# A hybrid decoder block on eight cores: a sixth chunk of x turned on chip, transposes in pairs over two PSUM banks, and shape constants made on GpSimd

## The chip, the cores and the metric

The kernel runs as one program on 8 cores of one Trainium2 chip. Each core computes 64 of the 512 tokens, and the cores exchange nothing. The time is the device time of the slowest core in microseconds; the median of 3 runs before the change is 512.49 us (511.64 to 512.6).

## What is computed

One layer, float32, D_MODEL 2048, 512 tokens, 8 + 8 heads of 128:

```
h = rms_norm(x, g_mix)
q_a, k_a, v_a, z_a, q_b, k_b, v_b, z_b, g_a, g_b = split(h @ w_in)
y_a = moba_attention(q_a, k_a, v_a, rel_bias) * silu(z_a)
y_b = retention(q_b, k_b, v_b) * silu(z_b)       # rotated q, k; decay gamma^(i-j)
merged = sigmoid(g_a) * (y_a @ w_a) + sigmoid(g_b) * (y_b @ w_b)
x = x + merged @ w_out
x = x + sigmoid(rms_norm(x, g_ple) @ w_ple_gate) * (p @ w_ple_proj)
return rms_norm(x, g_final)
```

## The kernel before

Every core reads all weights once, as 292 blocks of 128 x 1024 floats (512 KB), in one stream on SyncE's (SP's) DMA queue. In the same queue stand 8 blocks of x with channels on the partitions ("xT", all tokens), 3 blocks of x with tokens on the partitions ("xn"), and some small constants. A block lands in a slot of SBUF; SP waits before each issue (L740) until TensorE, or a split, has emptied the slot that the block is to take.

A planner written in plain Python (`Plan`, `make_plan`) writes one list of entries at build time. Each engine walks that list and does its part of each entry; SP walks nearly the same order (`queue_order`). The planner keeps two clocks of its own, `plan.pe` and `plan.dma`, and `fill` lets TensorE take the next "own" block only while `plan.dma` is at least `LEAD` behind `plan.pe`. Nothing of these clocks is measured; they only fix an order.

The kinds of entries, in the order of time:

- "own": a block of a weight against the core's 64 tokens, four matmuls in two column groups (L798, L799). 132 of them (the projections of h, and p) come before the context steps; the rest are the tail from about 396 us on. `RESERVE` keeps 14 of them for the stretch in which the softmax is worked out.
- "keys": retention's keys for all tokens, in three passes of split numbers (high x high, low x high, high x low: L788 to L790), two halves of 8 blocks, to about 178 us.
- "fold": for each of 16 channel tiles, the key weights of MoBA folded into the queries (L867); "scores_a": after two folds, the scores against x (L788 to L790 on 128 x 512 and smaller), 8 of them, to about 292 us.
- "x_turn": x with tokens on the partitions is needed by the context steps. For the first `TURNED` = 5 chunks (of 8) it isn't loaded but turned by TensorE from the split x in SBUF: per chunk 4 rounds of 4 transposes each (L955), high and low parts of two channel tiles. All rounds go through one PSUM bank, 3; ScalarE copies a high part out (L1202), VectorE a low part (L1416), and each round waits for the copy of the round before. The rounds stand one by one between folds and own blocks. Chunks 5, 6 and 7 come by DMA as "xn" blocks and are split by ScalarE and VectorE (L1093, L1283).
- "ctx" and "val": from about 308 to 395 us, 16 context steps (L788 to L790) and 32 blocks of value weights (L921). Two context steps free two slots in which x lay, and four value blocks free four slots; a context step itself takes no block from the stream.

Constants, all loaded through SP's queue before the change: `g_cols` (L744, the two gains), `eyes` (L746: the identity, a matrix `join` of four 64 x 64 identities, and log gamma), `halves_sb` (L747), `turn_sb` (L756: cos and sin of the rotation for 128 rows and 512 positions, of which the lower 64 rows repeat the upper ones, for sin with the other sign), `turn_own` (L757), and `gap` (L759: query position minus key position, or 1e38 where the key is not seen). ScalarE makes the decay from `gap` (L1109), and GpSimd, whose only work this is, scales it (L782).

Of the kernel before, what the change touches and what calls it, by code (L numbers as in the profile page):

```python
# [54 lines left out]
TURN_BANK, SCORE_BANK, FOLD_BANK, MEAN_BANK, X_BANK = 6, 7, 5, 2, 3  # L55
# [6 lines left out]
TURNED = 5  # L62
# [11 lines left out]
LEAD = 6.0  # L74
# [84 lines left out]
def make_plan():  # L159
# [6 lines left out]
    for k in range(CHUNKS):  # L166
# [65 lines left out]
    def x_turn(c, *rounds):  # L232
        if 0 <= c < TURNED:
            for i in rounds:
                step("x_turn", c, i)

    for c in range(CHUNKS):
        fold(2 * c)
        x_turn(c - 2, 0)
        fill(most=2, least=1)  # L240
        fold(2 * c + 1)
        x_turn(c - 2, 1)
        fill(most=2, least=1)
        x_turn(c - 2, 2)
        fill(most=1)
        x_turn(c - 2, 3)
        fill(least=1)
        if c:
            step("scores_a", c - 1)
    fill(least=1)  # L250
    x_turn(CHUNKS - 2, 0)
# [5 lines left out]
    plan.keep, n = 0, 0  # L257
    turns = [(c, i) for c in range(CHUNKS - 2, TURNED) for i in range(4) if (c, i) != (CHUNKS - 2, 0)]
    while turns or ("p_a", TT - 1) not in plan.entries:
        plan.own_step()  # L260
        n += 1
        if n % 2 == 0 and turns:
            step("x_turn", *turns.pop(0))
# [153 lines left out]
def shape_constants(core):  # L417
# [19 lines left out]
    diff = pos[:, None] - np.arange(S)[None, :]  # L437
    gap = np.tile(np.where(diff >= 0, diff, BIG).astype(f), (2, 1))
    log_gamma = np.repeat(np.log(gamma).astype(f).reshape(PAIRS, 2).T, OWN, axis=0)

    eye, own = np.eye(P, dtype=f), np.eye(OWN, dtype=f)
    turn = np.stack([cos, sin], axis=1)
    eyes = np.concatenate([eye, np.tile(own, (2, 2)), log_gamma], axis=1)
    halves = np.repeat(np.eye(2, dtype=f), OWN, axis=1)
    return {"c_onehot": onehot, "c_mask": mask, "c_turn": turn, "c_turn_own": np.ascontiguousarray(turn[:, :, pos]),
            "c_gap": gap, "c_eyes": eyes, "c_halves": halves}


def hybrid_block(nc, w_stream, x_t, x_n, x_tok, p_own, gains, g_final, rel_bias, c_onehot, c_mask, c_turn, c_turn_own,
                 c_gap, c_eyes, c_halves, out):  # L450
# [93 lines left out]
    x_junk = overlay(decay_at, 8 * KIB)("x_junk", [P, 2, CH])  # L544

    p_sb, _ = place("p_sb", [P, 2, OWN])
    eyes, _ = place("eyes", [P, 2 * P + PAIRS])
    ident, join, log_gamma = eyes[:, 0:P], eyes[:, P:2 * P], eyes[:, 2 * P:]
    halves_sb, _ = place("halves_sb", [2, P])
    ones, _ = place("ones", [P, P])  # L550
    g_cols, _ = place("g_cols", [P, 2, KT])
    gmix_col, gple_col = g_cols[:, 0, :], g_cols[:, 1, :]
# [23 lines left out]
    with ExitStack() as ctx:  # L576
# [3 lines left out]
        x_bank = bank[X_BANK]  # L580
# [9 lines left out]
        eyes_landed, bias_in_landed, turn_landed = sem("eyes_landed"), sem("bias_in_landed"), sem("turn_landed")  # L590
        gap_landed, table_landed, rows_landed = sem("gap_landed"), sem("table_landed"), sem("rows_landed")
        decay_made, rows_spread = sem("decay_made"), sem("rows_spread")
        p_landed = sem("p_landed")
# [109 lines left out]
        def _(sp):  # L703
# [24 lines left out]
            for e in QUEUE:  # L728
# [12 lines left out]
                elif kind == "load":  # L741
                    what = e[1]
                    if what == "gains":
                        sp.dma_start(g_cols[:, :, :], gains).then_inc(gains_landed, 16)  # L744
                    elif what == "eyes":
                        sp.dma_start(eyes[:, :], c_eyes).then_inc(eyes_landed, 16)  # L746
                        sp.dma_start(halves_sb[:, :], c_halves).then_inc(eyes_landed, 16)  # L747
# [7 lines left out]
                    elif what == "turn":  # L755
                        sp.dma_start(turn_sb[:, :, :], c_turn).then_inc(turn_landed, 16)  # L756
# [826 lines left out]
```

## Time and profile before

| what | value |
|---|---|
| median of 3 runs | 512.49 us |
| profiled execution, device time | 513.85 us |
| its span on the slowest core (core 0) | 512.1 us |
| spans of the other cores | 508.5 to 509.6 us |
| TensorE busy | 473.4 us (92%) |
| VectorE, ScalarE, GpSimd busy | 116.7, 121.9, 11.2 us |
| moved by DMA | 161.82 MB, mean 316 GB/s |

A busy TensorE is not one at its peak: the ends of its matmuls are modelled. The DMA line of the page is the mean busy share of the core's 16 DMA engines in 40 slices of the span; MB are millions of bytes, and KB in the DMA issues are 1024 bytes.

### The profile page before, as it was taken

The page shows a single profiled execution, that of the slowest core. Times are in us where ns is not written, and L with a number is a line of the kernel's source. Part 1 is how long each engine was busy: PE and PEld are TensorE (multiplying, and loading weights), DVE is VectorE, ACT ScalarE, POOL GpSimd, SP SyncE. Part 2 cuts the span into 40 slices and gives each one's busy share as a digit, 9 for nine tenths or more (in the row PEclk, how much of TensorE's full clock was granted, in tenths as well). Part 3 has the DMA queues.
Part 4 walks back from the last instruction along what each step waited for, and adds up shares of the span by engine and source line. Part 5 has one row for each costly group of instructions (what it writes and reads, how often), then busy time and mean ns, then how long its engine had stood idle before and what let it go on. Part 6 is the DMA issues. An engine that isn't in the chain of part 4 may idle for free.

```text
span 512.1 us, 7173 instructions; the slowest of 8 cores (508.5 to 512.1 us)
## 1 busy us (share of the span) xinstructions
PE 473.4 (92%) x3050; PEld 279.6 (55%) x3050; DVE 116.7 (23%) x195; ACT 121.9 (24%) x209; POOL 11.2 (2%) x12
## 2 busy tenths in 40 slices
PE   0999999999999987999999999999999999998775
PEld 0856573645565534566665827888887333332222
DVE  2357404712110151312111270000000111020012
ACT  3445517112110140212111042122423100011013
POOL 0000000350000000000000000000000000000000
PEclk9999999999999998999999999999999999998988
DMA  8999999999999999999999999999999999999991
GB/s 219 323 318 328 323 328 335 310 332 327 321 325 326 336 313 337 324 321 332 327 326 321 317 308 338 330 325 310 330 332 328 323 328 341 319 324 337 337 306 54
DMA packets 45351, 161.82 MB, mean 316 GB/s; under 512 B 5332, under 2 KB 5718, under 8 KB 45320
## 3 DMA queue, kind: packets, MB, share of 16 engines
q1 hardware_dynamic: 45160, 161.09, 96.5%
q8 instruction: 24, 0.39, 0.3%
q10 hardware_dynamic: 160, 0.28, 0.1%
q14 instruction: 7, 0.06, 0.1%
HBM read 160.81 MB, written 0.54 MB: 315 GB/s over the span
## 4 chain that ended last, share of the span: by engine, by line
PE 71%; DMA 24%; DVE 1%; ACT 1%; issue 1%; SPq 1%; ACTq 0%; DVEq 0%
PE bank L798 27%; DMA raw<-in_w_stream 22%; PE bank L788 11%; PE bank L789 10%; PE bank L790 10%; PE bank L921 6%; PE bank L867 2%; PE bank L955 2%; DMA g_cols<-in_gains 1%; PE bank L991 1%; SPq L740 1%; PE bank L928 1%; PE bank L799 0%; PE bank L997 0%; ACT x_sq L1099 0%
## 5 line engine op out<-in xcount | busy, mean ns | idle before, releaser
L798 PE MATMUL bank<-raw,h 128*64 128x512 f32 x256 | 120.7, 603 | 4.2 <-DMA raw<-in_w_stream 2.9
L799 PE MATMUL bank<-raw,h 128*64 128x512 f32 x256 | 120.7, 603 | 0.0
L798 PEld LDWEIGHTS bank<-raw,h 128*64 128x64 f32 x256 | 31.3, 136 | 63.6 <-issue 53.7
L788 PE MATMUL bank<-xT_hi,slot 128*128 128x512 f32 x128 | 53.1, 415 | 12.1 <-DVE slot L1283 12.1
L789 PE MATMUL bank<-xT_lo,slot 128*128 128x512 f32 x128 | 50.9, 398 | 0.0
L790 PE MATMUL bank<-xT_hi,slot 128*128 128x512 f32 x128 | 50.9, 398 | 0.0
L798 PE MATMUL bank<-raw,x_f 128*64 128x256 f32 (+1 forms) x96 | 36.0, 501 | 10.4 <-DMA raw<-in_w_stream 10.2
L788 PEld LDWEIGHTS bank<-xT_hi,slot 128*128 128x128 f32 x128 | 24.7, 193 | 27.6 <-issue 22.0
L799 PE MATMUL bank<-raw,x_f 128*64 128x256 f32 (+1 forms) x96 | 36.2, 502 | 0.0
L788 PE MATMUL bank<-weights,xn_hi 128*128 128x512 f32 x96 | 34.8, 363 | 1.0 <-issue 1.0
L789 PE MATMUL bank<-weights,xn_hi 128*128 128x512 f32 x96 | 34.2, 356 | 0.0
L790 PE MATMUL bank<-weights,xn_lo 128*128 128x512 f32 x96 | 34.0, 354 | 0.0
L799 PEld LDWEIGHTS bank<-raw,h 128*64 128x64 f32 x256 | 31.2, 136 | 0.0
L798 PEld LDWEIGHTS bank<-raw,x_f 128*64 128x64 f32 x96 | 12.0, 147 | 32.8 <-DMA raw<-in_w_stream 22.7
L921 PE MATMUL bank<-raw,ctx_sb 128*64 128x128 f32 x512 | 29.7, 274 | 0.0
L921 PEld LDWEIGHTS bank<-raw,ctx_sb 128*64 128x64 f32 x512 | 27.8, 137 | 1.1
L798 PE MATMUL bank<-raw,m_f 128*64 128x512 f32 x64 | 28.1, 594 | 0.0
L799 PE MATMUL bank<-raw,m_f 128*64 128x512 f32 x64 | 28.1, 594 | 0.0
L790 PEld LDWEIGHTS bank<-xT_hi,slot 128*128 128x128 f32 x128 | 24.6, 192 | 5.5
L789 PEld LDWEIGHTS bank<-xT_lo,slot 128*128 128x128 f32 x128 | 24.8, 194 | 5.0 <-issue 0.2
L1283 DVE TENSOR_TENSOR slot<-raw,slot 128x1024 fp32r<-128x1024 f32 x16 | 19.5, 1220 | 33.1 <-ACT slot L1093 32.9
L1093 ACT ACTIVATE slot<-raw 128x1024 fp32r<-128x1024 f32 x16 | 16.9, 1056 | 28.2 <-DMA raw<-in_w_stream 22.1
(163 smaller groups left out, 578.3 us busy)
## 6 DMA issues: line engine op xcount, KB each, us to landing
raw<-in_w_stream SPq DMA_DIRECT2D x292, 512.0 KB, 18.5
raw<-in_x_t SPq DMA_DIRECT2D x8, 512.0 KB, 17.3
raw<-in_x_n SPq DMA_DIRECT2D x3, 512.0 KB, 16.4
x_row<-in_x_tok SPq DMA_DIRECT2D x1, 512.0 KB, 7.8
turn_sb<-in_c_turn SPq DMA_DIRECT2D x1, 512.0 KB, 16.1
gap<-in_c_gap SPq DMA_DIRECT2D x1, 256.0 KB, 18.9
table<-bias_row SPq DMA_DIRECT2D x8, 32.0 KB, 11.4
out<-ple SPq DMA_DIRECT2D x1, 256.0 KB, 2.1
```

Source lines behind the costliest of these rows:

```text
L740: sp.dma_start(raw_of(s), src).then_inc(semaphore, 16)
L788: pe.matmul(acc, st_hi, mv_hi, start=first, stop=False)
L789: pe.matmul(acc, st_hi, mv_lo, start=False, stop=False)
L790: return pe.matmul(acc, st_lo, mv_hi, start=False, stop=last)
L798: pe.matmul(acc[0:OWN, :], st, left, start=first, stop=last)
L799: return pe.matmul(acc[OWN:P, :], st, right, start=first, stop=last)
L867: mm = pe.matmul(acc[w * OWN:(w + 1) * OWN, head * OWN:(head + 1) * OWN], part[:, head, w, :], q_a[:, head, :], start=head == 0, stop=head ...
L921: mm = pe.matmul(acc[w * OWN:(w + 1) * OWN, i * P:(i + 1) * P], part[:, head * OWN:(head + 1) * OWN], raw_of(s)[:, head * DH:(head + 1) * ...
L928: mm = pe.transpose(to[:, j * P:(j + 1) * P], row[:, j * P:(j + 1) * P], ident)
L955: mm = pe.transpose(x_bank[:, t * P:(t + 1) * P], x[:, t * P:(t + 1) * P], ident)
L1093: act.activation(hi, raw_of(s), COPY).then_inc(hi_ready, 1)
L1283: dve.tensor_tensor(lo, raw_of(s), hi.bitcast(F32), ALU.subtract).then_inc(lo_ready, 1)
```

## The change

Six chunks are turned rather than five, so one xn block (512 KB) is no longer loaded, and four rounds of transposes are added. The rounds go in pairs, a high part in bank 3 and the low part of the same tile in bank 7 (the bank of the retention scores, free by then); the pairs stand around the scores, none at the old places between folds. The identity and `join` are made by GpSimd with three affine selects from `ones`; log gamma and the core's positions travel with the gains in one load; `gap` is made by GpSimd with an iota and three elementwise operations, in two quarters of `decay` that aren't in use yet. cos and sin are loaded for 64 rows each, and ScalarE and VectorE write the other 64 (one operation each). `LEAD` goes from 6 to 8, and the times that the planner books for the small loads become smaller.

```diff
-TURN_BANK, SCORE_BANK, FOLD_BANK, MEAN_BANK, X_BANK = 6, 7, 5, 2, 3
+TURN_BANK, SCORE_BANK, FOLD_BANK, MEAN_BANK = 6, 7, 5, 2
+X_BANKS = 3, 7
-TURNED = 5
+TURNED = 6
+MIDDLE = 6
-LEAD = 6.0
+LEAD = 8.0
...
-            for name in ("gains", "eyes", "x_tok"):
+            for name in ("gains", "halves", "x_tok"):
-            plan.dma += 1.6
+            plan.dma += 1.3
...
-            plan.dma += 1.6
+            plan.dma += 0.9
         if k == 5:
-            plan.emit("load", "gap")
-            plan.dma += 0.8
+            job(0.0, "turn_spread")
...
+    pairs = [(c, half) for c in range(TURNED) for half in range(2)]
+
+    def turn_pair(scored):
+        if pairs and pairs[0][0] <= scored:
+            c, half = pairs.pop(0)
+            step("x_turn", c, 2 * half)
+            step("x_turn", c, 2 * half + 1)
 
     for c in range(CHUNKS):
         fold(2 * c)
-        x_turn(c - 2, 0)
         fill(most=2, least=1)
+        if c >= MIDDLE:
+            turn_pair(c - 2)
         fold(2 * c + 1)
-        x_turn(c - 2, 1)
         fill(most=2, least=1)
-        x_turn(c - 2, 2)
         fill(most=1)
-        x_turn(c - 2, 3)
         fill(least=1)
+        if c >= 3:
+            turn_pair(c - 2)
         if c:
             step("scores_a", c - 1)
+        if c >= 2:
+            turn_pair(c - 1)
     fill(least=1)
-    x_turn(CHUNKS - 2, 0)
+    turn_pair(CHUNKS - 2)
     step("scores_a", CHUNKS - 1)
...
-                        sp.dma_start(turn_sb[:, :, :], c_turn).then_inc(turn_landed, 16)
+                        sp.dma_start(turn_sb[0:P // 2, 0, :], c_turn[0]).then_inc(turn_landed, 16)
+                        sp.dma_start(turn_sb[P // 2:P, 1, :], c_turn[1]).then_inc(turn_landed, 16)
...
+            pool.wait_ge(consts_set, 2)
+            pool.affine_select(ident, ones[:, :], pattern=[[-1, P]], base=0, channel_multiplier=1, compare_op=ALU.is_equal,
+                               fill=0.0).then_inc(eyes_made, 1)
+            pool.wait_ge(eyes_made, 1)
+            for i, shift in enumerate((-OWN, OWN)):
+                pool.affine_select(join, join if i else ident, pattern=[[-1, P]], base=shift, channel_multiplier=1,
+                                   compare_op=ALU.not_equal, fill=1.0).then_inc(eyes_made, 1)
+                pool.wait_ge(eyes_made, 2 + i)
+            pool.iota(key_position, pattern=[[1, S]], base=0, channel_multiplier=0, allow_small_or_imprecise_dtypes=True
+                      ).then_inc(gap_made, 1)
+            pool.wait_ge(gains_landed, 16)
+            pool.wait_ge(gap_made, 1)
+            pool.tensor_scalar(gap[:, :], key_position, own_position, -1.0, ALU.subtract, ALU.mult).then_inc(gap_made, 1)
+            pool.wait_ge(gap_made, 2)
+            pool.tensor_scalar(unseen, gap[:, :], 0.0, BIG, ALU.is_lt, ALU.mult).then_inc(gap_made, 1)
+            pool.wait_ge(gap_made, 3)
+            pool.tensor_tensor(gap[:, :], gap[:, :], unseen, ALU.add).then_inc(gap_made, 1)
...
-                    if i % 2:
-                        pe.wait_ge(xn_hi_ready, ft + 1)
-                    elif ft:
-                        pe.wait_ge(xn_lo_ready, ft)
+                    if ft:
+                        pe.wait_ge(xn_lo_ready if i % 2 else xn_hi_ready, ft)
+                    elif i:
+                        pe.wait_ge(pB_lo_ready, PAIRS)
...
+                elif kind == "turn_spread":
+                    act.wait_ge(turn_landed, 48)
+                    act.activation(turn_sb[P // 2:P, 0, :], turn_sb[0:P // 2, 0, :], COPY).then_inc(cos_spread, 1)
...
+                elif kind == "turn_spread":
+                    dve.wait_ge(turn_landed, 48)
+                    dve.tensor_scalar(turn_sb[0:P // 2, 1, :], turn_sb[P // 2:P, 1, :], -1.0, None, ALU.mult).then_inc(sin_spread, 1)
```

## Rows read from the trace of the kernel before

**Rows 1.** The page: DMA share (tenths) and rate in 40 slices of the span.

```profile
DMA  8999999999999999999999999999999999999991
GB/s 219 323 318 328 323 328 335 310 332 327 321 325 326 336 313 337 324 321 332 327 326 321 317 308 338 330 325 310 330 332 328 323 328 341 319 324 337 337 306 54
```

**Rows 2.** Busy time by stretch: stretch, length, engines, TensorE clock, DMA share, GB/s.

```profile
8.00:496.00 488.00, 463.40 (x2982) 273.77 (x2984) 111.76 (x182) 115.75 (x197) 10.98 (x8) 0.99 1.00 325
400.00:448.00 48.00, 48.00 (x228) 16.53 (x226) 4.14 (x6) 1.79 (x3) 0.00 (x0) 1.00 1.00 329
```

**Rows 3.** The DMA issues: count, KB each, median us from issue to landing.

```profile
raw<-in_w_stream SPq DMA_DIRECT2D x292, 512.0 KB, 18.5
...
raw<-in_x_n SPq DMA_DIRECT2D x3, 512.0 KB, 16.4
...
turn_sb<-in_c_turn SPq DMA_DIRECT2D x1, 512.0 KB, 16.1
gap<-in_c_gap SPq DMA_DIRECT2D x1, 256.0 KB, 18.9
...
eyes<-in_c_eyes SPq DMA_DIRECT2D x1, 130.0 KB
```

**Rows 4.** The chain that ended last: start, us, what; two places.

```profile
177.71 20.49 DMA raw<-in_w_stream
...
441.89 23.08 DMA raw<-in_w_stream
```

**Rows 5.** SP's own waits, 320 to 360 us: total, times, longest.

```profile
SPq L740 <- PE bank L790: 26.6, 4, 6.8
```

**Rows 6.** From issue (L740) to landing, blocks issued in 292 to 294 us.

```profile
DMA to landing us min/median/max: 9.1/10.6/12.2
```

**Rows 7.** The same for 348 to 350 us.

```profile
DMA to landing us min/median/max: 10.1/11.1/11.6
```

**Rows 8.** Stretches of 2 us around the first low reserve (columns as in rows 2).

```profile
292.00:294.00 2.00, 2.00 (x14) 1.04 (x14) 1.31 (x4) 0.00 (x0) 0.00 (x0) 1.00 0.86 240
294.00:296.00 2.00, 2.00 (x12) 0.61 (x10) 1.93 (x5) 0.28 (x1) 0.00 (x0) 1.00 0.82 262
```

**Rows 9.** Stretches of 2 us at the end of the stream.

```profile
498.00:500.00 2.00, 2.00 (x18) 1.30 (x16) 0.00 (x0) 0.00 (x0) 0.00 (x0) 0.75 0.33 133
...
502.00:504.00 2.00, 1.83 (x16) 0.93 (x16) 0.82 (x2) 0.51 (x2) 0.00 (x0) 1.00 0.06 27
```

**Rows 10.** The chain around the transposes: two rounds, and the one long wait.

```profile
212.01 0.68 DVE weights L1405 x4
212.69 0.60 DVE qk_lo L1411
213.29 0.61 DVE xn_lo L1416
...
222.27 0.59 PE bank L955 x4
```

**Rows 11.** Stretches of 2 us in which TensorE waited, then ran slower.

```profile
196.00:198.00 2.00, 0.44 (x4) 0.00 (x0) 0.22 (x1) 0.00 (x0) 0.00 (x0) 1.00 1.07 320
198.00:200.00 2.00, 1.75 (x6) 0.69 (x8) 0.00 (x0) 0.00 (x0) 0.00 (x0) 0.66 0.96 354
200.00:202.00 2.00, 2.00 (x5) 0.49 (x2) 0.38 (x1) 0.00 (x0) 0.00 (x0) 0.50 0.96 332
```

**Rows 12.** GpSimd's eight operations on 128 x 512: duration ns min/median/max.

```profile
L782 POOL TENSOR_TENSOR decay<-decay,inv_x x8: 1268/1284/2134, 98.0 to 108.0; 128x512 f32<-128x512 f32 x8
```

**Rows 13.** The chain at the start: VectorE's first splits, TensorE's first use of `eyes`.

```profile
9.20 1.42 DVE xT_lo L1277 x2
10.71 1.24 DVE slot L1283
...
20.44 0.87 PE bank L928 x8
```

**Rows 14.** Timeline: the VectorE operation that met GpSimd's first one at 98 us.

```profile
97.83 1.16 DVE L1283 TENSOR_TENSOR slot<-raw,slot 128x1024 fp32r<-128x1024 f32 x1
```

More of the change, by code:

```diff
@@ L256, in make_plan @@
         plan.chain((soft, "soft", b), (exp, "exp", b), (norm, "norm", b), (turn, "turn_a", b), (0.0, "p_a", b))
-    plan.keep, n = 0, 0
-    turns = [(c, i) for c in range(CHUNKS - 2, TURNED) for i in range(4) if (c, i) != (CHUNKS - 2, 0)]
-    while turns or ("p_a", TT - 1) not in plan.entries:
+    while pairs or ("p_a", TT - 1) not in plan.entries:
+        turn_pair(CHUNKS - 1)
         plan.own_step()
-        n += 1
-        if n % 2 == 0 and turns:
-            step("x_turn", *turns.pop(0))
+        plan.own_step()
     plan.keep = KEPT
@@ L436, in shape_constants, with hybrid_block @@
     gamma = 1.0 - 2.0 ** (-5.0 - np.arange(NH))
-    diff = pos[:, None] - np.arange(S)[None, :]
-    gap = np.tile(np.where(diff >= 0, diff, BIG).astype(f), (2, 1))
+    position = np.tile(pos.astype(f), 2)[:, None]
     log_gamma = np.repeat(np.log(gamma).astype(f).reshape(PAIRS, 2).T, OWN, axis=0)
-    eye, own = np.eye(P, dtype=f), np.eye(OWN, dtype=f)
     turn = np.stack([cos, sin], axis=1)
-    eyes = np.concatenate([eye, np.tile(own, (2, 2)), log_gamma], axis=1)
+    cols = np.concatenate([log_gamma, position], axis=1)
     halves = np.repeat(np.eye(2, dtype=f), OWN, axis=1)
[L445 to L450, printed above, removed]
+    return {"c_onehot": onehot, "c_mask": mask, "c_turn": np.ascontiguousarray(np.stack([cos[:DH // 2], sin[DH // 2:]])), "c_turn_own": np.ascontiguousarray(turn[:, :, pos]),
+            "c_cols": cols, "c_halves": halves}
+def hybrid_block(nc, w_stream, x_t, x_n, x_tok, p_own, cols, g_final, rel_bias, c_onehot, c_mask, c_turn, c_turn_own,
+                 c_halves, out):
     bias_row = nc.dram_tensor("bias_row", [NH, REV], F32)
@@ L544, in hybrid_block @@
     x_junk = overlay(decay_at, 8 * KIB)("x_junk", [P, 2, CH])
+    key_position, unseen = decay[:, 2, :], decay[:, 3, :]
     p_sb, _ = place("p_sb", [P, 2, OWN])
-    eyes, _ = place("eyes", [P, 2 * P + PAIRS])
-    ident, join, log_gamma = eyes[:, 0:P], eyes[:, P:2 * P], eyes[:, 2 * P:]
+    eyes, _ = place("eyes", [P, 2 * P])
+    ident, join = eyes[:, 0:P], eyes[:, P:2 * P]
     halves_sb, _ = place("halves_sb", [2, P])
     ones, _ = place("ones", [P, P])
-    g_cols, _ = place("g_cols", [P, 2, KT])
-    gmix_col, gple_col = g_cols[:, 0, :], g_cols[:, 1, :]
+    cols_sb, _ = place("cols_sb", [P, 2 * KT + PAIRS + 1])
+    gmix_col, gple_col, log_gamma = cols_sb[:, 0:KT], cols_sb[:, KT:2 * KT], cols_sb[:, 2 * KT:2 * KT + PAIRS]
+    own_position = cols_sb[:, 2 * KT + PAIRS:]
     turn_own, _ = place("turn_own", [P, 2, OWN])
@@ L743, in _ @@
                     if what == "gains":
[L744 to L747, printed above, removed]
+                        sp.dma_start(cols_sb[:, :], cols).then_inc(gains_landed, 16)
+                    elif what == "halves":
+                        sp.dma_start(halves_sb[:, :], c_halves).then_inc(halves_landed, 16)
                     elif what == "x_tok":
@@ L1201, in _ @@
                     act.wait_ge(x_turned, 2 * ft + 1)
-                    act.activation(xn_hi[:, ft, :, :], tiles(x_bank[:, :]), COPY).then_inc(xn_hi_ready, 1)
+                    act.activation(xn_hi[:, ft, :, :], tiles(bank[X_BANKS[0]][:, :]), COPY).then_inc(xn_hi_ready, 1)
                 elif kind == "exp":
@@ L1381, in _ @@
                     dve.wait_ge(step_done, W_OF["keys", half, CHUNKS - 1] + 1)
-                    dve.wait_ge(turn_landed, 32)
+                    dve.wait_ge(cos_spread, 1)
+                    dve.wait_ge(sin_spread, 1)
                     if half:
@@ L1415, in _ @@
                     dve.wait_ge(x_turned, 2 * ft + 2)
-                    dve.tensor_copy(xn_lo[:, ft, :, :], tiles(x_bank[:, :])).then_inc(xn_lo_ready, 1)
+                    dve.tensor_copy(xn_lo[:, ft, :, :], tiles(bank[X_BANKS[1]][:, :])).then_inc(xn_lo_ready, 1)
                 elif kind == "soft":
@@ L1557 @@
         "x_n": np.ascontiguousarray(x.reshape(TT, P, KT // 2, 2, P).transpose(2, 1, 3, 0, 4).reshape(KT // 2, P, STEP)[TURNED:]),
-        "gains": np.stack([given[name].reshape(KT, P).T for name in ("g_mix", "g_ple")], axis=1),
         "g_final": np.ascontiguousarray(given["g_final"].reshape(2, 4, 2, P).transpose(2, 0, 1, 3).reshape(2, STEP)),
@@ L1561 @@
     }
+    gains = [given[name].reshape(KT, P).T for name in ("g_mix", "g_ple")]
     maps = []
@@ L1564 @@
         pos = own_positions(core)
+        constants = shape_constants(core)
         maps.append({
             **shared,
+            "cols": np.concatenate([*gains, constants.pop("c_cols")], axis=1),
             "x_tok": to_rows(x[pos]),
             "p_own": np.ascontiguousarray(p[pos].T.reshape(2, P, OWN).transpose(1, 0, 2)),
-            **shape_constants(core),
+            **constants,
         })
```

26 lines of the change are left out of this document (11 added, 15 removed).

## Prediction

> **What bounds the kernel now.** I read the page's slices first. From the second to the thirty-ninth the 16 DMA engines are busy nine tenths or more, and the rate stays between 306 and 341 GB/s, whichever stage TensorE is in [rows 1]. The view by stretches says it sharper: from 8 to 496 us the DMA share is 1.00 at 325 GB/s [rows 2]. The stream is nearly all of what is moved: 292 blocks of weights of 512 KB each [rows 3]. So the end of the stream is set by bytes over rate, as long as there is always something in the queue. One block costs 524,288 B / 325 GB/s = 1.61 us.
>
> TensorE is busy 463 of these 488 us [rows 2], which invites the view that it bounds too. Two views tell against that. The chain that ended last runs through TensorE for most of its length, but the two DMA pieces in it last 20.5 and 23.1 us [rows 4], for a block that takes 1.61 us by itself: what they wait for is the queue of a dozen blocks ahead. And in 400 to 448 us TensorE does 228 matmul records in 48 us, which is 57 blocks at four records each, or 0.84 us a block [rows 2], against 1.61 us that a block takes to arrive. It eats a store laid up before, finds it empty near 442 us, where the last long DMA piece of the chain begins, and from there waits for the stream. What TensorE does earlier reaches the end only through the slots: where it frees none for long, SP can't issue, the queue runs low and the DMA engines idle.
>
> **Where the queue runs low.** In the context stretch SP waits 26.6 us in 320 to 360 us, up to 6.8 us at a time, for context steps, which free a slot only in pairs [rows 5]. How low the queue is, the time from issue to landing of the first blocks after such a wait tells: 18.5 us is the median [rows 3], 10.1 us at 348.7 us [rows 7], 9.1 us at 292.6 us [rows 6]. Taking off the block's own 1.61 us leaves 8.5 and 7.5 us of work in the engine that is furthest behind. The engines aren't level: at the end of the stream the share falls to 0.33 and, 4 us on, to 0.06 [rows 9], while the last blocks still come, so the last engine ends some 4 to 5 us after the mean. The mean reserve at the low points is then about 4 us (8.5 - 4.5), and the foremost engines idle before that is gone. At the 9.1 us low they did: shares of 0.86 and 0.82 in two stretches of 2 us [rows 8] are 0.28 + 0.36 = 0.64 us lost. At the 10.1 us low I read nearly nothing lost.
>
> **The bytes.** Removed: one xn block, 512 KB; half of turn_sb, 256 KB; gap, 256 KB; eyes, 130 KB [rows 3]. Added: five columns of 128 rows to the gains, 2.5 KB on 16 KB. Sum 512 + 256 + 256 + 130 - 2.5 = 1151.5 KB = 1.179 MB. At 325 GB/s [rows 2] this is 3.63 us. Three of the four stood in the queue before 60 us, and the xn block near 296 us, so up to the low point at 292 us the stream is 2.0 us ahead, and behind it 3.6 us.
>
> The rate of 325 GB/s is taken from this trace. The Trainium skill (HBM Reference, Specifications (TRN2)) gives about 358 GB/s as a core's share where both cores of a pair stream; by that page's figure the same bytes would be an estimated 3.3 us. The trace stays below it in every slice, so its own rate stands.
>
> **TensorE's work.** Added: four rounds of transposes at 0.59 us [rows 10], 2.35 us. Removed: the waits that the single bank caused. Of these one is real: at 212 to 213.9 us TensorE stood behind three pieces of VectorE in a row (0.68 + 0.60 + 0.61 = 1.9 us, [rows 10]). Elsewhere the rounds stand behind own blocks and fold steps and follow without a gap, and I count nothing. In the new order a high round waits for the ScalarE copy of the pair before and a low round for the VectorE copy, both a scores step or several blocks old: nothing added. Both rounds of a pair now queue copies on ScalarE and VectorE at once; each is 0.6 to 0.7 us [rows 10] and runs beside a scores step, in which neither has other work. The low round's wait for bank 7 asks for work that stood before the second scores step already.
>
> TensorE also waits for the stream before 292 us: 1.56 us in 196 to 198 us, after which the clock is granted at 0.66 and 0.50 for 4 us [rows 11], the lower of its two levels (1.2 GHz against 2.4), which costs 0.68 + 1.0 = 1.7 us of work. A stream 2.0 us ahead takes all or part of that wait away, and perhaps the slow stretch. So TensorE reaches the context steps later by d = 2.35 - 1.9 = +0.45 us if nothing of this comes, and by 0.45 - 1.6 - 1.7 = -2.8 us if all does. I take -1.0, nearer to the first, because an order of matmuls that is shifted may make another such wait.
>
> **The rest.** The longer LEAD moves own blocks behind keys. But the planner's bookings for small loads fall by 0.3 + 0.7 + 0.8 = 1.8 us, and only the difference between its two clocks counts, so from the sixth keys step on the margin is 0.2 us off that of before, less than the 0.7 us by which one own block moves it. The cap of RESERVE still leaves 118 own blocks ahead of the last scores step and 14 beside the softmax. I count nothing for it; bounds are one block earlier or later, 0.84 us either way in d. ScalarE's and VectorE's copies for turn_sb stand behind the sixth keys step and are needed when the eighth is done; both engines are busy a quarter of the time over the span [rows 2]. Nothing for them; if both blocked the splits of a keys step, 0.7 us. The split of one xn block (1.24 us of VectorE, as in rows 13) falls away behind cover: nothing. SP issues three transfers less and one more.
>
> GpSimd was idle until 98 us. Its new work is seven operations; the nearest row is 1.28 us for 128 x 512 [rows 12], so some 9 us if each is like it, and up to 2.13 us each, 15 us. The identity is needed at 20 us [rows 13], join a little later, gap not before the sixth keys step. Three of them wait for the gains, as VectorE's first splits at 9.2 us do, and the first matmul awaits these [rows 13]. In the trace the two engines met once, at 98 us: the GpSimd operation was the one that took 2.13 us [rows 12], VectorE's took 1.16 us [rows 14], no more than the 1.24 us of the same operation without GpSimd beside it [rows 13]. So GpSimd pays, and that is covered. The other bound, by which VectorE pays and its first splits take twice their 1.42 + 1.24 us [rows 13], makes TensorE start 2.7 us later; that is the bad end of d: +0.45 + 0.84 + 2.7 = +4.0 us. The Trainium skill (GPSIMD Engine Reference, Key points) says that GpSimd shares its SBUF interfaces with VectorE and contends with instructions of two SBUF inputs, which these splits are. By that rule alone either of the two may be the one that waits; the trace agrees that there is a price and puts it on GpSimd.
>
> **The sum.** The stream needs 3.63 us less; against this the reserve at the low points of the context stretch falls by 3.6 + d = 2.6 us (before 292 us by 2.0 + d = 1.0 us). Lost before: 0.64 us at a low 1 us deeper than the usual one. Lost now, between nothing and all of the 2.6 us; since the mean reserve is 4 us and what is lost once is reserve at the next low, I take 0.6 us more than before, near the row of 9.1 us. Change: -3.63 + 0.6 = -3.0 us. The profiled execution took 513.85 us for a span of 512.1 us and would come to 510.8 us; its time lies 1.36 us over the median, from which I count: 512.49 - 3.0 = 509.5 us. A change of 0.2% (1.0 us) is about what can be told from none.
>
> **Rivals.**
> - Forecast, 67%: 508.2 (nothing lost, and the 0.64 us of before regained) to 511.0 us (2.1 us lost).
> - More than the bytes, 10%: nothing is lost, the 0.64 us is regained (508.2 us), and the rate rises, since fewer short rows are mixed into the stream. The slices vary from 306 to 341 GB/s [rows 1]; 0.2% in the mean are 1.0 us, 507.2 us. For it: the small loads come in rows of 1 to 2 KB, the blocks in rows of 4 KB. Against: they are 0.6 MB of 161 MB, and the slices in which they come are no slower than the others.
> - The slots take over, 15%: the reserve is smaller than I read it, the whole 3.6 us comes back as idle DMA in the context stretch, and the time is that of the slots, 512.0 us (511.5 to 512.5). For it: SP waits for TensorE in every period of that stretch. Against: the share stays at 1.00 there.
> - Slower, 8%: TensorE comes later to the context steps. Place: the low points between 292 and 392 us. Price: with d = +4.0 us the reserve falls by 7.6 us. If 4 us of that are covered, 3.6 are lost and the gain is just gone; if, as at the 9.1 us low, idling begins 1 us down [rows 6 to 8] and little is covered, 5 us are lost: +1.4 us, 513.9 us. It decides for slower once d passes the usable reserve, between 1 and 4 us.
>
> **How the numbers follow.** Faster by over 0.2% (below 511.47 us): the forecast, the better case and a little of the third, 0.79. Within 0.2%: 0.13. Slower: 0.08. The range takes in the forecast, most of the better case and half of the third: 507.6 to 512.0 us.
>
> **What would show it.** The moved bytes fall to 160.6 MB at the same 325 GB/s, and the DMA share falls under 0.9 near 498 - 3.6 = 494.5 us. The first landings after the long SP waits in 320 to 392 us are 7.5 to 9 us, with shares of 0.85 to 0.95 in single stretches. The group of transposes, L955 before, has 96 and waits for VectorE only in the first pair. The long wait at 196 us is shorter. It would be wrong if the DMA share in 300 to 400 us fell to 0.97 or less (then the third case), if the rate per core changed, or if the softmax stretch were left with fewer than 14 own blocks.

## The result, and the profile after

The kernel after takes 508.72 us (median of 10 runs, 508.21 to 510.61), the kernel before 512.29 us beside it (10 runs, 511.31 to 512.65). The ratio is 0.9939 [0.9928, 0.995], or -3.1 us [-3.7, -2.6]; the medians differ by 3.57 us. Predicted were 509.5 us and -3.0 us.

The spans of the eight cores were 508.5 to 509.6 us before, with core 0 alone at 512.1, and are 502.9 to 506.5 us after. The median core goes from 509.05 to 505.25 us, by 3.8 us; over all executions of the kernel after it is 505.8 us, 3.3 us less than in the one profile before. The slowest core, which the profile shows, is core 0 before and core 7 after, and the difference of these two, 5.6 us, is not the change's alone: core 0 lay 3.05 us behind its median core, core 7 lies 1.25 us behind its own. On the chips of the experiments below, many executions of every kernel had pairs of cores at a clock of 0.81 to 0.96, so the spans given there are medians over those cores whose pair stayed at 0.975 or more; n is their number.

The page after, DMA share and rate in 40 slices (before: [rows 1]):

```profile
DMA  8999999999999999999999999999999999999992
GB/s 217 326 327 319 324 336 314 327 328 330 319 313 336 333 316 336 331 332 294 340 334 305 330 331 332 313 322 337 337 311 321 337 322 331 327 338 310 329 329 90
...
DMA packets 44935, 160.64 MB, mean 317 GB/s; under 512 B 5300, under 2 KB 5558, under 8 KB 44904
```

Busy time by stretch, core 7 after, columns as in [rows 2]:

```profile
8.00:490.00 482.00, 458.90 (x3004) 275.46 (x3004) 115.24 (x184) 116.46 (x199) 17.58 (x11) 0.99 1.00 326
...
300.00:400.00 100.00, 97.16 (x845) 79.90 (x846) 5.57 (x8) 26.32 (x48) 0.00 (x0) 0.98 1.00 326
196.00:198.00 2.00, 2.00 (x12) 1.31 (x9) 0.69 (x1) 0.00 (x0) 0.00 (x0) 1.00 1.03 358
...
492.00:494.00 2.00, 1.64 (x16) 0.64 (x12) 0.00 (x0) 0.00 (x0) 0.00 (x0) 1.00 0.92 285
494.00:496.00 2.00, 0.97 (x10) 0.57 (x8) 1.24 (x3) 0.87 (x3) 0.00 (x0) 1.00 0.44 174
496.00:498.00 2.00, 1.73 (x15) 0.81 (x14) 0.03 (x1) 0.12 (x2) 0.00 (x0) 1.00 0.22 90
```

The stream is still the bound: share 1.00, 326 GB/s, 1.18 MB less. The share falls under 0.9 at 494 us; the prediction said 494.5. The wait for the stream at 196 us [rows 11] is gone. In its place every core waits 2.6 us at once for `qk_lo` (L1437) near 190 us, where before two cores waited 0.3 and 1.3 us for it. On cores 0, 3, 4 and 5 the clock falls behind this wait; core 0 after:

```profile
190.00:194.00 4.00, 1.44 (x26) 1.31 (x26) 3.13 (x5) 0.00 (x0) 0.00 (x0) 0.77 1.01 323
194.00:198.00 4.00, 4.00 (x27) 1.64 (x24) 0.86 (x2) 0.60 (x1) 0.00 (x0) 0.80 0.99 342
```

Core 7, busy for 1.43 us of the same 190 to 194 us, keeps a clock of 1.00. From the first fold to the first value block the four slowed cores take 125.7 to 125.9 us, the other four 124.3 to 124.4 us: the slow stretch costs 1.3 to 1.6 us.

The DMA issues after (as [rows 3]) and the chain that ended last (as [rows 4]):

```profile
raw<-in_x_n SPq DMA_DIRECT2D x2, 512.0 KB, 18.5
...
turn_sb<-in_c_turn SPq DMA_DIRECT2D x2, 128.0 KB, 15.5
```

```profile
441.17 18.46 DMA raw<-in_w_stream
...
481.20 17.60 DMA raw<-in_w_stream
```

From 441 us on the chain is long DMA pieces with TensorE only between them: the tail waits for the queue.

**TensorE in pairs.** The transposes after (L973), core 7:

```profile
L973 PE MATMUL bank<-eyes,xT_hi x48: 272/273/330, 211.1 to 276.2; 128*128 128x128 f32 x48
...
L973 PE MATMUL bank<-eyes,xT_lo x48: 272/273/273, 211.5 to 276.6; 128*128 128x128 f32 x48
its engine sat idle before it (us, times) until:
  issue: 5.7, 7
```

96 of them, and no wait for a copy. The next two fences show their cost in the chain of waits, a lone round of before on its core 1, and pairs of after on its core 7 (start, us, what):

```profile
236.20 0.59 PE bank L955 x4
236.79 0.57 PE bank L798
...
237.37 0.42 PE bank L798
```

```profile
246.91 1.02 PE bank L973 x8
...
251.72 0.90 PE bank L973 x8
```

A lone round costs 0.59 us, and the own block behind it takes 0.57 where the usual one takes 0.42, together 0.74 us. A pair takes 0.90 to 1.02 us, 0.48 us a round. So 20 x 0.74 = 14.8 us went and 24 x 0.48 = 11.5 us came: TensorE does 3.3 us less, where I had booked 2.35 us more. From the first fold to the first value block the eight cores take 129.2 us before and 125.1 us after (medians). That difference isn't the rounds' alone: waits for the stream of 1.0 to 4.5 us a core are gone from it, the wait for `qk_lo` has come, and one own block more stands there (55, not 54). The pair e9 and e10 below is the cleaner measure.

The first fold itself starts 1.0 us later (mean of the cores, 182.0 to 183.0 us), so the value blocks begin 3.6 us sooner in the mean and 2.4 us sooner at the median core. Two waits for VectorE account for most of it, the first of them on core 7 after:

```profile
99.29 0.47 PE L806 MATMUL bank<-xT_hi,slot 128*128 128x512 f32 x1 [1.02 <-DVE slot L1305]
```

It is 1.0 us on seven cores and 0.4 us on core 2, against 0.2 us at most before; the second is 0.5 us at 117 us on every core, and before there was none. With 0.23 us at the start (below), and less the 0.84 us of the own block that now stands behind the first fold, this makes 0.9 us. Both waits are in e10 too, where the constants are loaded (0.4 to 0.8 us on five cores, and 0.5 us on all), so they belong to the new order with its `LEAD`.

**The reserve.** From issue to landing in 310 to 395 us, first core 1 before, then core 7 after:

```profile
DMA to landing us min/median/max: 14.3/18.1/20.8
```

```profile
DMA to landing us min/median/max: 12.7/17.5/20.2
```

The lowest landing there was 9.8 us on core 0 before and 11.4 to 14.3 us on the seven others; after it is 9.1 to 13.4 us. Core 0, on which [rows 5 to 8] and [rows 11] were read, was the exception: it alone had the slow stretch at 198 us before, and it came to the value blocks at 316.2 us, the others at 309.7 to 313.3 us.

**The start.** The three elementwise operations of GpSimd's new work (the selects and the iota are done at 3 us), then VectorE's first splits beside it, timeline of core 7 after (start, us, engine, line, operation):

```profile
8.80 2.00 POOL L788 TENSOR_SCALAR gap<-decay,cols_sb 128x512 f32<-128x512 f32 x1 [5.85 <-DMA cols_sb<-in_cols]
10.89 1.99 POOL L790 TENSOR_SCALAR decay<-gap 128x512 f32<-128x512 f32 x1
12.97 1.70 POOL L792 TENSOR_TENSOR gap<-gap,decay 128x512 f32<-128x512 f32 x1
```

```profile
9.68 1.41 DVE L1299 SCALAR_TENSOR_TENSOR xT_lo<-raw,cols_sb,xT_hi 128x512 fp32r<-128x512 f32 x2 [8.59 <-ACT xT_hi L1106]
11.19 1.45 DVE L1305 TENSOR_TENSOR slot<-raw,slot 128x1024 fp32r<-128x1024 f32 x1
12.78 2.44 DVE L1299 SCALAR_TENSOR_TENSOR xT_lo<-raw,cols_sb,xT_hi 128x512 fp32r<-128x512 f32 x2
```

VectorE pays too: 1.45 us for what takes 1.23 us alone, and 2.44 us for the pair that takes 1.41. Its first pair, 1.1 us of it beside GpSimd's first operation, takes 1.41 us and pays nothing. On every core the first matmul comes 3.11 us after the first split, where it came 2.88 us after it before. That is 0.23 us on the path to the first matmul.

### The profile page after: what moved, and what is told of

Read it like the earlier page. It is cut to its first block, busy times and chain, and to the rows that moved or that the text cites. A ratio compares the mean times of both kernels' runs of the same rounds, so it can differ in the third digit from the quotient of the medians.

```text
span 506.5 us, 7222 instructions; the slowest of 8 cores (502.9 to 506.5 us)
## 1 busy us (share of the span) xinstructions
PE 467.4 (92%) x3066; PEld 279.8 (55%) x3066; DVE 120.0 (24%) x197; ACT 122.6 (24%) x211; POOL 19.2 (4%) x19
## 4 chain that ended last, share of the span: by engine, by line
PE 77%; DMA 12%; DVE 5%; ACT 3%; issue 2%; SPq 0%; DVEq 0%; ACTq 0%
PE bank L816 28%; PE bank L806 12%; PE bank L807 11%; PE bank L808 11%; DMA raw<-in_w_stream 11%; PE bank L939 6%; PE bank L885 3%; PE bank L973 2%; ACT k_swap L1206 2%; DMA cols_sb<-in_cols 1%; DVE k_rot L1419 1%; DVE k_swap L1416 1%; PE bank L946 1%; PE bank L1010 1%; DVE slot L1305 1%
## 5 line engine op out<-in xcount | busy, mean ns | idle before, releaser
L816 PE MATMUL bank<-raw,h 128*64 128x512 f32 x256 | 117.2, 597 | 0.8 <-ACT t_gb L1160 0.8
L817 PE MATMUL bank<-raw,h 128*64 128x512 f32 x256 | 117.2, 597 | 0.0
L816 PEld LDWEIGHTS bank<-raw,h 128*64 128x64 f32 x256 | 32.2, 137 | 59.7 <-issue 58.0
L816 PE MATMUL bank<-raw,x_f 128*64 128x256 f32 (+1 forms) x96 | 35.1, 482 | 11.9 <-DMA raw<-in_w_stream 11.6
L817 PE MATMUL bank<-raw,x_f 128*64 128x256 f32 (+1 forms) x96 | 35.3, 483 | 0.0
L817 PEld LDWEIGHTS bank<-raw,h 128*64 128x64 f32 x256 | 32.2, 137 | 0.0
L1305 DVE TENSOR_TENSOR slot<-raw,slot 128x1024 fp32r<-128x1024 f32 x16 | 20.7, 1301 | 24.9 <-ACT slot L1113 24.8
L1243 ACT ACTIVATE ctx_sb<-bank 128x512 f32<-128x512 f32 x24 | 14.4, 600 | 46.8 <-PE bank L808 46.8
## 6 DMA issues: line engine op xcount, KB each, us to landing
table<-bias_row SPq DMA_DIRECT2D x8, 32.0 KB, 12.2
```

Source lines behind the costliest of these rows:

```text
L816: pe.matmul(acc[0:OWN, :], st, left, start=first, stop=last)
L817: return pe.matmul(acc[OWN:P, :], st, right, start=first, stop=last)
L1243: act.activation(ctx_sb[:, n % CTX_RING, :, :].rearrange("p w (h b t) -> p (w h) b t", h=NH, b=TT) [:, :, 2 * half:2 * half + 2, :], acc[: ...
L1305: dve.tensor_tensor(lo, raw_of(s), hi.bitcast(F32), ALU.subtract).then_inc(lo_ready, 1)
```

## The experiments

They ran on three other chips (e1 to e4 on one, e5 to e8 and e9 to e12 on the others), whose stream moved at 329 to 331 GB/s instead of 325 to 327. Each kernel is compared with the kernel before on its own chip; the changed kernel ran again only on the second (e5). 1.179 MB are 3.56 us at 331 GB/s, one xn block 1.58 us, the constants 0.655 MB or 1.98 us.

| kernel | bytes against before, as us | span, us (n) | before beside it (n) | change |
|---|---|---|---|---|
| e1_turned5 | -1.98 | 499.5 (34) | 501.1 (50) | -1.6 |
| e2_turned7 | -5.1 | 501.2 (36) | 501.1 (50) | +0.1 |
| e3_turned8 | -6.7 | 503.6 (24) | 501.1 (50) | +2.5 |
| e4_old_order_turned6 | -1.58 | 504.2 (34) | 501.1 (50) | +3.1 |
| e5_changed_again | -3.56 | 498.2 (88) | 501.1 (202) | -2.9 |
| e6_lead6 | -3.56 | 503.4 (36) | 501.1 (202) | +2.3 |
| e7_constants_loaded | -1.58 | 499.6 (84) | 501.1 (202) | -1.5 |
| e8_transposes_twice | -3.56 | 502.9 (74) | 501.1 (202) | +1.8 |
| e9_before_profiled | 0 | 501.8 (70) | 501.6 (164) | +0.2 |
| e10_pairs_alone | 0 | 502.2 (96) | 501.6 (164) | +0.6 |
| e11_gap_later | -3.56 | 498.2 (46) | 501.6 (164) | -3.4 |
| e12_lead9 | -3.56 | 499.5 (46) | 501.6 (164) | -2.1 |

### How many chunks: 5, 7 and 8

```diff
-TURNED = 6
+TURNED = 5
```

> The changed kernel with TURNED = 5 again: one xn block of 512 KB more is loaded, four rounds of transposes fewer; pairs, banks, LEAD and constants as in the changed kernel. Theory of bytes (the end follows moved bytes at 325 GB/s, whatever TensorE does before the context steps): removed against before are 0.655 MB, 2.0 us, so 510.3 us where before is 512.3 us and the changed kernel 508.7 us. Rival (the gain came from TensorE reaching the context steps earlier, by the pairs and the order): this kernel has 2.35 us less TensorE work than the changed one and the same pairs, so it is as fast or faster, 508.0 to 508.7 us.

Span 499.5 against 501.1 us, -1.6 us for 1.98 us of bytes. Share 1.00 throughout, the lowest landing in the context stretch 8.7 to 13.2 us. The new order is worth nothing by itself (e10), so the constants pay alone, and nearly at the rate.

```diff
-TURNED = 6
+TURNED = 7
```

> The changed kernel with TURNED = 7: only chunk 7 is loaded as an xn block. Theory of bytes: 0.524 MB less than the changed kernel, 1.6 us less, 507.1 us. Rival (slots: 2.35 us more TensorE work and 1.6 us less reserve before the context steps are lost as idle DMA): 508.7 to 510 us, with landings under 9 us and DMA shares under 0.95 at the low points between 290 and 390 us.

501.2 us: the gain is gone, although 0.524 MB less is loaded than with six. On the six cores at full clock the lowest landings are 4.1 to 5.7 us and the shares 0.95 to 1.00 in 270 to 310 us, 0.96 to 0.99 in 310 to 395 us. The rival on the slots held, not the theory of bytes.

```diff
-TURNED = 6
+TURNED = 8
```

> The changed kernel with TURNED = 8: all chunks turned, no xn block at all; chunk 7 is turned after the last scores step, between own blocks. Theory of bytes: 1.049 MB less than the changed kernel, 3.2 us, 505.5 us. Rival (slots): TensorE has 4.7 us more work than in the changed kernel and the reserve falls by 3.2 + 4.7 us, so the reserve at the low points is gone and the time is 508 to 511 us.

503.6 us, slower than before. Stretches of core 7 of this kernel, and its landings in 300 to 395 us:

```profile
270.00:310.00 40.00, 37.91 (x236) 23.03 (x233) 17.40 (x46) 11.43 (x30) 0.00 (x0) 1.00 0.93 304
310.00:395.00 85.00, 83.35 (x788) 72.19 (x786) 1.19 (x2) 20.17 (x40) 0.00 (x0) 1.00 0.90 298
```

```profile
DMA to landing us min/median/max: 4.6/8.0/12.8
```

The third rival has come true here. A share of 0.90 over 85 us is 8.5 us of idle DMA, more than the 6.7 us that the bytes save; the other cores with full clock show 0.90 to 0.94. From the first fold to the first value block the quickest core takes 122.3 us with five chunks, 124.4 with six (e5), 126.6 with seven and 126.8 with eight: the sixth and the seventh chunk add 2.1 to 2.2 us each, some 0.5 us a round. The eighth adds 0.2 us, but with it 130 own blocks stand ahead of the context steps and not 132, so it costs about as much as the others. So both sides shrink the reserve: the stream is earlier and TensorE later, until the slots bound.

### The same chunk in the old order

The kernel before with one number changed:

```diff
-TURNED = 5
+TURNED = 6
```

> The kernel before with TURNED = 6 and nothing else: old order of rounds, one bank, LEAD 6, all constants loaded. Theory of bytes: 0.524 MB less than before, 1.6 us, 510.7 us where before is 512.3 us. Rival (the pairs in two banks are what makes room for the sixth chunk): the single rounds and their waits push TensorE back and the time stays at 512 us or above.

504.2 us against 501.1: 3.1 us slower, though 1.58 us of bytes are gone. The waits of core 3 in 270 to 312 us (total, times, longest) and its stretches:

```profile
PE bank L955 <- DVE xn_lo L1416: 1.4, 1, 1.4
...
PE bank L955 <- ACT xn_hi L1202: 0.7, 1, 0.7
```

```profile
280.00:285.00 5.00, 3.97 (x16) 3.44 (x17) 0.98 (x2) 0.60 (x1) 0.00 (x0) 0.66 0.99 338
285.00:290.00 5.00, 5.00 (x34) 4.67 (x33) 0.00 (x0) 0.00 (x0) 0.00 (x0) 1.00 0.85 293
290.00:295.00 5.00, 5.00 (x28) 2.57 (x29) 3.39 (x8) 0.43 (x1) 0.00 (x0) 1.00 0.20 61
```

The last rounds stand behind the copies of the single bank, 2.1 us, and the clock is granted at 0.66 in the stretch behind. Ten us later the queue is dry: a share of 0.20 over 5 us is 4.0 us lost in one place. Core 3 is the worst; the others show shares of 0.89 to 0.98 over 270 to 310 us. From fold to value block this kernel takes 131 to 133 us, against 127 us before (e9). So the sixth chunk alone would have been a loss, and the new order is what makes room for it. Which part of that order does it, the two banks, the new places or `LEAD` 8, wasn't tested one by one.

### The order alone

The changed kernel with five chunks and all constants loaded as before, so that it moves the bytes of before. Beside it the kernel before again, for its profile.

```diff
-TURNED = 6
+TURNED = 5
...
-            for name in ("gains", "halves", "x_tok"):
+            for name in ("gains", "eyes", "x_tok"):
...
-            job(0.0, "turn_spread")
+            plan.emit("load", "gap")
```

> The kernel before as it is, profiled beside the next three. Where its undisturbed cores end at 501 us, the DMA rate of this chip is near 331 GB/s and landings at the low points between 280 and 392 us are lower than the 11 to 14 us that seven of eight cores showed in the first profile: 6 to 11 us.

> The order of the changed kernel (pairs in two banks, LEAD 8, its bookings) with TURNED = 5 and the constants loaded: the same bytes as before. Theory of bytes: the time of before within 0.5 us, although TensorE reaches the context steps 4 to 7 us earlier. Rival (TensorE and slots set the time of this chip): 1 us or more under before.

e9: ratio 0.9993 [0.9979, 1.0006]. e10: 1.0005 [0.9995, 1.0015]. As expected, the lowest landings in e9 are lower than on the first chip, 8.1 to 10.6 us. Core 2 takes 127.2 us from fold to value block in e9 and 122.4 us in e10 with the same 20 rounds. TensorE waits 2.7 and 2.6 us in that stretch, and e10 has one own block more in it (0.84 us), so the rounds save 4.8 + 0.84 = 5.6 us, close to 20 x (0.74 - 0.48) = 5.2 us. Nothing of that reaches the end. The landings tell where it went, core 2 of e10 in 300 to 395 us:

```profile
DMA to landing us min/median/max: 13.7/17.9/20.3
```

The lowest was 10.0 us on that core in e9. What TensorE saves lies in the queue as reserve. This is the plainest evidence that the stream bounds: the same bytes, 4.8 us less of TensorE, the same time.

### The constants alone taken back, and the change again

```diff
-            for name in ("gains", "halves", "x_tok"):
+            for name in ("gains", "eyes", "x_tok"):
...
-            job(0.0, "turn_spread")
+            plan.emit("load", "gap")
```

> The changed kernel as it is, beside the next three on one chip, as their base. Theory: 3.1 to 3.6 us under before. On a chip whose DMA rate is nearer 332 than 325 GB/s, TensorE and the slots count for more: with TURNED = 5 an undisturbed core gained 1.6 us there, and the sixth chunk is worth between 0 and 1.6 us more, so 1.6 to 3.2 us under before.

> The changed kernel with the constants loaded as before (eyes 130 KB, gap 256 KB, turn_sb 512 KB), nothing made by GpSimd and no copies for turn_sb; six chunks, pairs, order and LEAD as in the changed kernel. Theory of bytes: 0.655 MB more than the changed kernel, 2.0 us slower than it. Rival (the constants were hidden, the turning alone brought the gain): within 0.5 us of the changed kernel.

e5: ratio 0.9949 [0.9925, 0.9972], spans -2.9 us. e7: spans -1.5 us for 1.58 us of bytes, so the constants are worth 1.4 us of their 1.98; its ratio, 1.0001 [0.9971, 1.0031], is of the slowest core of each execution and shows no gain. I lean on the spans and count e7 as the weaker of the two readings. Its start shows what VectorE's first splits take without GpSimd, core 2 of e7:

```profile
8.42 1.41 DVE L1278 SCALAR_TENSOR_TENSOR xT_lo<-raw,g_cols,xT_hi 128x512 fp32r<-128x512 f32 x2 [7.39 <-ACT xT_hi L1087]
9.93 1.23 DVE L1284 TENSOR_TENSOR slot<-raw,slot 128x1024 fp32r<-128x1024 f32 x1
13.38 1.42 DVE L1278 SCALAR_TENSOR_TENSOR xT_lo<-raw,g_cols,xT_hi 128x512 fp32r<-128x512 f32 x2 [2.23 <-ACT xT_hi L1087]
```

### LEAD: 6 and 9

```diff
-LEAD = 8.0
+LEAD = 6.0
```

> The changed kernel with LEAD = 6.0 instead of 8.0, nothing else; its clocks book less for the small loads, so own blocks stand earlier between the keys (5, 9, 11, 14 own blocks ahead of keys steps 2 to 5 instead of 2, 6, 8, 11). Theory of bytes: the same time as the changed kernel within 0.5 us, since both have 118 own blocks ahead of the last scores step. Rival (the longer lead keeps TensorE from waiting for blocks that haven't landed): waits of TensorE for w_stream between 20 and 200 us grow by 2 us or more, and the time by 1 us or more where the slots count.

503.4 us, 5.2 us slower than the changed kernel beside it (ratio to before 1.0125 [1.007, 1.0181]). Core 3, stretches around the first folds:

```profile
188.00:192.00 4.00, 1.57 (x36) 1.13 (x36) 2.21 (x4) 2.46 (x5) 0.00 (x0) 1.00 1.01 327
192.00:196.00 4.00, 0.44 (x4) 0.00 (x0) 3.69 (x7) 0.22 (x1) 0.00 (x0) 0.95 1.00 344
196.00:200.00 4.00, 3.38 (x36) 2.24 (x38) 1.85 (x3) 0.60 (x1) 0.00 (x0) 0.50 1.00 345
270.00:310.00 40.00, 38.02 (x257) 22.98 (x256) 15.62 (x43) 10.37 (x28) 0.00 (x0) 1.00 0.93 298
```

With the smaller bookings and the old LEAD the planner gives TensorE its own blocks earlier: 5, 9, 11 and 14 ahead of the second to fifth keys steps, against 2, 6, 8 and 11 with LEAD 8 and 5, 8, 9 and 13 before. Ahead of the first fold stand 80, against 77 and 78. Eighty are five whole units of sixteen, so the output of the fifth unit (`t_gb`, L1160) now stands ahead of the rotation of the keys in ScalarE's list. The timeline of ScalarE, core 3 of e6 and then core 3 of e5:

```profile
183.41 0.69 ACT L1160 ACTIVATE t_gb<-bank,inv_half 128x512 f32<-128x512 f32 x1 [20.12 <-PE bank L817]
184.12 4.91 ACT L1206 ACTIVATE k_swap<-bank 64x512 f32<-64x512 f32 x8
```

```profile
179.91 4.91 ACT L1206 ACTIVATE k_swap<-bank 64x512 f32<-64x512 f32 x8 [17.48 <-DVE k_rot L1411]
```

VectorE's part of the rotation (L1411) starts at 178.1 us in e6 and at 179.1 us in e5, ScalarE's part 6.0 us behind it in e6 and 0.8 us in e5: it waits 5.2 us longer, for own blocks that TensorE does after the keys. TensorE then waits 6.7 us for `qk_lo` (2.55 and 4.18 us) instead of 2.6 us, and the clock is granted at 0.50 in the next 4 us: 2.0 us of matmul time for a fold that takes 1.15 us in the changed kernel. It comes to the value blocks 5.6 us later (mean of the cores), with the lowest landings at 3.2 to 4.9 us and the share at 0.92 to 0.98 in 270 to 310 us. The theory of bytes, the same time within 0.5 us, missed; the rival held in its size, but the wait is for `qk_lo` and not for the stream.

```diff
-LEAD = 8.0
+LEAD = 9.0
```

> The changed kernel with LEAD = 9.0. With LEAD = 6 the undisturbed cores took 5.2 us longer than with 8, with 10 us of waiting near 190 us, where the folds stand behind the rotation of the keys on VectorE. If the margin still helps, 0.3 to 1 us less than the changed kernel; if 8 is enough, the same within 0.3 us; if own blocks now lack between the early keys steps and the second half, up to 2 us more.

Ratio 0.9957 [0.9942, 0.9971], no better than LEAD 8. By the spans it gains 2.1 us where e11 (LEAD 8, below) gains 3.4 us on the same chip. It starts the first fold 1.5 us later than e11 (183.6 against 182.0 us, means), and its lowest landings are 4.2 to 9.1 us against 6.8 to 9.4 us.

### More work for TensorE

Each high round of transposes is issued twice, with the same output: 48 transposes more.

```diff
-                    for t in range(TT):
+                    for t in [*range(TT)] * (2 - i % 2):
```

> The changed kernel with each high round of transposes done twice (48 transposes more, about 12 x 0.45 = 5.4 us more of TensorE before 280 us), same bytes, same output. Theory that TensorE before the context steps has a reserve: landings at the low points between 280 and 392 us fall from 13 us to about 7 to 8, some DMA time is lost, and the kernel is 0.5 to 2.5 us slower than the changed one. Rival (the stream alone counts): same time within 0.3 us. Rival (TensorE alone counts): 5.4 us slower.

Fold to value block goes from 124.4 to 129.6 us (the quickest cores), +5.2 us, and the span from 498.2 to 502.9 us: 4.7 of 5.2 us come through, more than the 0.5 to 2.5 us that I had expected. Core 2, 270 to 310 us:

```profile
270.00:310.00 40.00, 38.02 (x263) 22.68 (x262) 15.62 (x43) 9.77 (x27) 0.00 (x0) 1.00 0.88 281
```

Its lowest landing in 275 to 300 us is 4.9 us. The fourth rival's mechanism is real, and the point from which it decides lies on this chip below 1 us of added work: there is almost no usable reserve behind the changed kernel on this chip. With e10, which has 4.8 us less of TensorE than its before and no gain, the two sides of the bound are both shown: the stream on one, TensorE through the slots on the other.

### GpSimd's gap later

The three elementwise operations wait until two blocks of x are split and squared:

```diff
+            pool.wait_ge(x_summed, 2)
             pool.wait_ge(gains_landed, 16)
```

> The changed kernel with GpSimd's three operations for gap held back until three chunks of x are squared and summed (some 30 us), away from VectorE's first splits. In the changed kernel VectorE's third and fourth split parts took 2.44 us together beside GpSimd instead of 1.41, and the first matmul came at 12.8 instead of 12.1 us. Expected: first matmul at about 12.1 us; the end within 0.3 us of the changed kernel by the theory of bytes, up to 1 us earlier if TensorE's start counts.

Ratio 0.9937 [0.9922, 0.9952]: the best of all by its number, within the interval of e5's 0.9949. Core 0, VectorE at the start, and both engines where they meet now:

```profile
8.87 1.42 DVE L1300 SCALAR_TENSOR_TENSOR xT_lo<-raw,cols_sb,xT_hi 128x512 fp32r<-128x512 f32 x2 [7.78 <-ACT xT_hi L1107]
10.38 1.23 DVE L1306 TENSOR_TENSOR slot<-raw,slot 128x1024 fp32r<-128x1024 f32 x1
12.62 1.42 DVE L1300 SCALAR_TENSOR_TENSOR xT_lo<-raw,cols_sb,xT_hi 128x512 fp32r<-128x512 f32 x2 [1.01 <-ACT xT_hi L1107]
...
28.44 1.84 DVE L1300 SCALAR_TENSOR_TENSOR xT_lo<-raw,cols_sb,xT_hi 128x512 fp32r<-128x512 f32 x2
```

```profile
28.70 2.37 POOL L789 TENSOR_SCALAR gap<-decay,cols_sb 128x512 f32<-128x512 f32 x1 [25.75 <-DVE x_sq L1313]
```

First split to first matmul is 2.88 us again on all cores, so the gap later returns 0.23 us there, not the 0.7 us that the expectation read from two different cores. Moved to 28.7 us, the same operations make VectorE's pair take 1.84 us there. So GpSimd is shown to be the cause of the longer splits: they are gone from the start and come back where its work is. Not every operation beside it is longer, though: L1306 at 30.2 us takes 1.21 us.

## Why the prediction came out right, point by point

- **The bound and the bytes: right.** 3.63 us were worked out, 3.57 us lie between the medians, 3.3 to 3.8 between the median cores. e10 (no bytes, no gain), e1, e5, e7 and e11 give back 0.8 to 0.96 of what their bytes cost, and e2 and e3, where the share falls, give back none. The Trainium skill (HBM Reference, Specifications (TRN2)) has about 358 GB/s for a core in a pair; the runs show 325 to 327 and 329 to 331, and the time followed these.
- **The reserve: wrong.** The 0.6 us of the sum that were lost at the low points did not occur: the share is 1.00 there on the profiled core after. The step failed where it took core 0 for the kernel: its low points of 9.1 and 9.8 us and its loss of 0.64 us were its own, and seven cores had 11 us or more. The reserve was also expected to fall by 2.6 us, to landings of 7.5 to 9 us; they are 9.1 us or more, and the lowest landing of a core falls from 12.2 to 11.7 us in the mean of the cores. In the sum this is 0.6 us, and the interval of the ratio (-3.7 to -2.6 us) can't tell -3.0 from -3.6. On the chip of e5 the same kernel has lowest landings of 4.8 to 8.1 us and gains 2.9 of 3.56 us: there such a term is seen.
- **TensorE's rounds: wrong in sign.** +2.35 us were booked, -3.3 us is what the chain's rows give. The prediction priced a round by its own 0.59 us and not by what stands behind it, and priced a paired one as a lone one; e9 against e10 gives 5.6 us for the same 20 rounds. The 1.9 us taken off for the wait at 212 us was the length of VectorE's work in the chain; TensorE itself stood idle for 1.18 us of it, on core 0 before:

```profile
213.94 0.66 PE L955 MATMUL bank<-eyes,xT_hi 128*128 128x128 f32 x4 [1.18 <-DVE xn_lo L1416]
```

- **The arrival at the value blocks: right in sign, by luck in part.** It is 2.4 (median core) to 3.6 us (mean) sooner, not 1.0. Terms that the sum didn't have stand against each other: cheaper rounds on one side, on the other the first fold 1.0 us later and the slow stretch on four cores. The time came out all the same because TensorE's terms hardly reach the end where the queue stays this full: with landings of 9.1 us or more the share is 1.00. That is argued from e10; on the chip of the result no run varied TensorE's work alone.
- **The waits: half right.** L973 waits for no copy, as said, and the wait at 196 us is gone. But that wait was as long only on core 0, and after the change TensorE waits 2.6 us at once for `qk_lo` near 190 us on every core, with a slow stretch behind it on four. The prediction allowed for another such wait without naming one.
- **LEAD at nothing: right for the sum, by luck, and wrong as a bound.** The margin of 0.2 us was said to keep the own blocks within one of before from the sixth keys step on. The lists differ by more: 32 own blocks stand ahead of the eleventh keys step, 41 before. Ahead of the first fold they differ by one, 77 against 78. Without the longer LEAD the same kernel has 80 there and loses 5.2 us (e6); its trace puts the loss on ScalarE's order, which changes at just that number. The bound of 0.84 us priced TensorE's blocks alone and left out the order that they set on ScalarE.
- **GpSimd: the estimate failed, the cover held.** "GpSimd pays" was read from one meeting at 98 us [rows 12, 14]. Both can pay. GpSimd's tensor_tensor takes 1.70 us beside VectorE and 1.27 us alone (e11); its tensor_scalar shows no price at the start, 1.99 us beside VectorE and 2.06 us nearly alone in e11. VectorE pays 0.22 us on one operation and 1.03 on the next. The Trainium skill (GPSIMD Engine Reference, Key points) says that GpSimd contends with VectorE instructions of two SBUF inputs. These are such instructions, and by that rule the trace agrees for these two, e11 as well, while the first pair beside GpSimd took its usual 1.41 us. The price before the first matmul is 0.23 us, far from the 2.7 us of the bad end.
- **The rivals.** Neither of the last two came about on this change, and both were then made: the slots bound with seven and eight chunks, and TensorE's lateness costs in e8, e6 and e4. A rate that rises with fewer short rows was not seen: 325 to 327 GB/s on the eight cores before, 326 to 327 after.

## What to carry to other kernels

Price an added matmul group by the whole gap that it makes in its neighbours' flow, and look whether grouping two of them changes that price. Where a stream bounds and a store of slots stands between it and the compute engine, read the time from issue to landing at its low points on every core and not on the profiled one alone: it says how much compute may be added before bytes saved are worth nothing. When two changes are made at once, one that makes room and one that uses it, test each alone; here the first alone gives nothing (e10) and the second alone loses (e4). And where several engines walk one list, a block that moves by one place on one engine can reorder another: look at what each engine's list says there (e6).

## What the runs showed of the hardware

- On cores at full clock the mean share in 270 to 310 or 310 to 395 us fell under 0.97 only where the lowest landing was 3.1 to 6.2 us; with 9 us or more it was 0.97 to 1.00. A block by itself takes 1.6 us, so some engines idle well before the queue is empty.
- The same kernel's stream ran at 325 to 327 GB/s on one chip and at 330 to 331 GB/s on another (e9), over 8 to 490 us.
- The same wait of 2.6 us near 190 us, with TensorE busy for 1.43 and 1.44 us of 4 us, left the clock at 1.00 on core 7 and at 0.77 on core 0 of one execution.
- Four transposes of 128 x 128 alone between own blocks cost 0.74 us, in groups of eight 0.45 to 0.51 us per four.
- GpSimd's elementwise work on 128 x 512 raised two of VectorE's two-input operations from 1.41 to 2.44 us (a pair of 128 x 512) and from 1.23 to 1.45 us (128 x 1024), and left another pair beside it at 1.41 us. GpSimd's tensor_tensor took 1.70 us instead of 1.27.
